# Gate, up and block three's up projections: one 512-column matmul for the rounded weights, and a sum of halves in the drain

### What is the reference?

```python
def second_block(x, w_in, ..., w_out, ln1_g, ln1_b, w_gate_up, w_down, ln2_g, ln2_b):
    ...
        x = layer_norm(alpha * x + mix, ln1_g[l], ln1_b[l])
        gu = jnp.einsum('bsd,df->bsf', x, w_gate_up[l])
        hid = jax.nn.silu(gu[..., :D_FF]) * gu[..., D_FF:]
        ffn = jnp.einsum('bsf,fd->bsd', hid, w_down[l])
        x = layer_norm(alpha * x + ffn, ln2_g[l], ln2_b[l])
    return x

def third_block(x, w_in, ..., w_out, ln1_g, ln1_b, w_up, w_down, ln2_g, ln2_b):
    ...
        x = layer_norm_3(ALPHA * x + jnp.einsum('bse,ed->bsd', mixed, w_out[l]), ln1_g[l], ln1_b[l])
        h = jnp.square(jax.nn.relu(jnp.einsum('bsd,df->bsf', x, w_up[l])))
        x = layer_norm_3(ALPHA * x + jnp.einsum('bsf,fd->bsd', h, w_down[l]), ln2_g[l], ln2_b[l])
    return x
```

### What does the change do?

In the three projections the activations and their remainder stand side by side in one tensor, `x_both`. For each block of 128 x 128 weights, the rounded weights meet both in one matmul of 512 columns, whose two halves fall into the two halves of a PSUM bank; a second matmul, of 256 columns, adds remainder of weights x rounded activations to the first half. A tile takes four banks instead of two, so that two tiles fill the eight. The halves are summed while draining: ScalarE copies the second half to SBUF, VectorE adds the first half to it, and then follow Silu and the multiplication, or Relu and Square, out of SBUF. The other projections keep three matmuls of 256 or 512 columns.

```diff
--- before.py
+++ after.py
@@ -197,8 +197,8 @@
         w_hi = sb("w_hi", [P, RING, CH, TW], F32R)
         w_lo = sb("w_lo", [P, RING, CH, TW], F32R)
         xT_at = free[0]
-        x_hi = sb("x_hi", [P, KT, S], F32R)
-        x_lo = sb("x_lo", [P, KT, S], F32R)
+        x_both = sb("x_both", [P, 2, KT, S], F32R)
+        x_hi, x_lo = x_both[:, 0], x_both[:, 1]
         xT = sb("xT", [P, 2 * KT, S], at=xT_at)
         xtok_at = free[0]
         xtok = sb("xtok", [P, 2, D])
@@ -309,6 +309,7 @@
         mm_ready, mm_used, vec_ready, act_ready = sem("mm_ready"), sem("mm_used"), sem("vec_ready"), sem("act_ready")
         fac_ready, fac_used = sem("fac_ready"), sem("fac_used")
         lam_landed, hid_ready = sem("lam_landed"), sem("hid_ready")
+        cross_out, gate_silu, up_whole, relu_done = (sem(k) for k in ("cross_out", "gate_silu", "up_whole", "relu_done"))
         conv_ready, silu_done, wide_order = sem("conv_ready"), sem("silu_done"), sem("wide_order")
         lm_ready, xp_ready, xs_ready, yp_ready, inv_ready = (sem(k) for k in (
             "lm_ready", "xp_ready", "xs_ready", "yp_ready", "inv_ready"))
@@ -581,6 +582,19 @@
                         pe.wait_ge(xTp_used, base + c + 1)
                     chunk(g + c, more)
                     x = src(c, s)
+                    if kind == "wide":
+                        for k in range(CH):
+                            for e in range(width // P):
+                                wv = [v[:, s, k, e * P:(e + 1) * P] for v in (w_hi, w_lo)]
+                                first = pe.matmul(ps[:, 4 * u + e, :].rearrange("p (h s) -> p h s", h=2), wv[0],
+                                                  x_both[:, :, c * CH + k, :], start=(c == 0 and k == 0), stop=False)
+                                last = pe.matmul(ps[:, 4 * u + e, 0:S], wv[1], x_hi[:, c * CH + k, :], start=False,
+                                                 stop=(c == chunks - 1 and k == CH - 1))
+                                if k == 0 and e == 0:
+                                    first.then_inc(w_used[(g + c - 1) % RING], 1)
+                        if c == chunks - 1:
+                            last.then_inc(tile_done[u], 1)
+                        continue
                     for k in range(CH):
                         for e in range(width // P if kind == "F" else 2):
                             go, end = c == 0 and k == 0, c == chunks - 1 and k == CH - 1
@@ -612,14 +626,14 @@
                     pe.wait_ge(tile_free[u], sec.tiles[u] + it)
                     tile(kind, u, sec.chunk(u, 0), sec.more(it), sec.chunks, src, width, side=side)
 
-            def project_opening(name, normed=True, side=None):
+            def project_opening(name, normed=True, side=None, kind="F"):
 
                 sec, base = plan[name], n.now(xTp_used)
                 transpose_x(range(4), normed)
                 for t, u, it in tiles_of(pe, sec, side is not None, opens=True):
                     first = isinstance(t, int) and t == 0
                     pe.wait_ge(tile_free[u], sec.tiles[u] + it)
-                    tile("F", u, sec.chunk(u, 0), sec.more(it), sec.chunks, stationary(x_hi, x_lo), TW,
+                    tile(kind, u, sec.chunk(u, 0), sec.more(it), sec.chunks, stationary(x_hi, x_lo), TW,
                          (normed, base) if first else None, None if first else side)
 
             def in_parts(parts):
@@ -1057,7 +1071,7 @@
             square_sums(d_sq, GD_H, 1)
 
             project("wout2", "T", in_parts(lambda c: 1 if c < 4 else c - 2))
-            project_opening("gu")
+            project_opening("gu", kind="wide")
             pe.wait_ge(h_primed, AHEAD)
             project("down2", "T", hidden)
 
@@ -1076,7 +1090,7 @@
                 at = MIXED[c] * CH
                 return [v[:, at:at + CH, :] for v in (y_hi, y_lo)]
             project("wout3", "T", mixed)
-            project_opening("up3")
+            project_opening("up3", kind="wide")
             pe.wait_ge(h_primed, 2 * AHEAD)
             project("down3", "T", hidden)
 
@@ -1385,16 +1399,22 @@
             pass_by("wo", unroll=True)
             ln_roots()
 
+            def cross_half(u):
+
+                act.activation(f_sg[:, u], ps[:, 4 * u:4 * u + 4, S:2 * S], ACT.Copy).then_inc(cross_out, 1)
+
             def hidden_gate(name, then):
 
                 sec = plan[name]
                 for t, u, it in tiles_of(act, sec, opens=True):
                     splits(sec, u, it, before=opening(t, then))
+                    act.wait_ge(tile_done[u], sec.tiles[u] + it + 1)
                     if u == 0:
-                        act.wait_ge(tile_done[0], sec.tiles[0] + it + 1)
                         act.wait_ge(tile_free[1], sec.tiles[1] + it)
-                        act.activation(f_sg[:, 0].rearrange("p a s -> p (a s)"),
-                                       ps[:, 0:2, :].rearrange("p a s -> p (a s)"), ACT.Silu).then_inc(tile_free[0], 1)
+                    cross_half(u)
+                    if u == 0:
+                        act.wait_ge(tile_free[0], sec.tiles[0] + it + 1)
+                        act.activation(f_sg[:, 0], f_sg[:, 0], ACT.Silu).then_inc(gate_silu, 1)
 
 
             for t, u, it in tiles_of(act, plan["cval"], True):
@@ -1483,10 +1503,11 @@
             for t, u, it in tiles_of(act, sec, opens=True):
                 splits(sec, u, it, before=opening(t, lambda: load_ln(I["ln2_g_3"], I["ln2_b_3"])))
                 act.wait_ge(tile_done[u], sec.tiles[u] + it + 1)
+                cross_half(u)
                 v = f_sg[:, u].rearrange("p a s -> p (a s)")
-                act.activation(v, ps[:, 2 * u:2 * u + 2, :].rearrange("p a s -> p (a s)"), ACT.Relu)\
-                   .then_inc(tile_free[u], 1)
                 act.wait_ge(tile_free[u], sec.tiles[u] + it + 1)
+                act.activation(v, v, ACT.Relu).then_inc(relu_done, 1)
+                act.wait_ge(relu_done, t + 1)
                 act.activation(hid[:, ds(4 * t, 4), :].rearrange("p a s -> p (a s)"), v, ACT.Square)\
                    .then_inc(hid_ready, 1)
             act.wait_ge(hid_ready, sec.n)
@@ -2154,15 +2175,23 @@
             over()
             layer_norm("wo")
 
+            def whole(u, count):
+
+                dve.wait_ge(cross_out, count)
+                return tt(f_sg[:, u], ps[:, 4 * u:4 * u + 4, 0:S], f_sg[:, u], ALU.add)
+
             def hidden_up(name):
                 sec = plan[name]
                 for t, u, it in tiles_of(dve, sec, opens=True):
                     splits(sec, u, it, before=opening(t))
-                    if u == 1:
-                        dve.wait_ge(tile_done[1], sec.tiles[1] + it + 1)
-                        dve.wait_ge(tile_free[0], sec.tiles[0] + it + 1)
-                        tt(hid[:, ds(4 * it, 4), :].rearrange("p a s -> p (a s)"), f_sg[:, 0].rearrange("p a s -> p (a s)"),
-                           ps[:, 2:4, :].rearrange("p a s -> p (a s)"), ALU.mult).then_inc(tile_free[1], 1)
+                    halves = whole(u, 2 * it + u + 1)
+                    if u == 0:
+                        halves.then_inc(tile_free[0], 1)
+                    else:
+                        halves.then_inc(up_whole, 1)
+                        dve.wait_ge(up_whole, it + 1)
+                        dve.wait_ge(gate_silu, it + 1)
+                        tt(hid[:, ds(4 * it, 4), :], f_sg[:, 0], f_sg[:, 1], ALU.mult).then_inc(tile_free[1], 1)
 
             sec = plan["cval"]
             for t, u, it in tiles_of(dve, sec, True):
@@ -2341,6 +2370,7 @@
             layer_norm("wout3")
             for t, u, it in tiles_of(dve, plan["up3"], opens=True):
                 splits(plan["up3"], u, it, before=opening(t))
+                whole(u, plan["gu"].n + t + 1).then_inc(tile_free[u], 1)
             prime_hidden("down3", 1)
             layer_norm("down3", hidden=True)
             normed_cols(2)
```

### Where does the old version spend its time?

The page is one execution under the profiler, slowest core; times in us unless marked ns, Lnnn a source line. Parts: engine busy times, 40 slices in busy tenths (PEclk is TensorE's granted clock), DMA queues, the critical chain, the costliest instruction groups (busy, mean ns, idle before and its releaser), DMA issues.

```text
span 3720.7 us, 60369 instructions
## 1 busy us (share of the span) xinstructions
PE 3504.9 (94%) x24552; PEld 3284.9 (88%) x24552; DVE 2229.5 (60%) x2903; ACT 1592.3 (43%) x1915; POOL 6.3 (0%) x9
## 2 busy tenths in 40 slices
PE   8999999999999875789999999989999999999998
PEld 8898999999889864768999998889999799997886
DVE  6667554544568967565444446776766644446776
ACT  4345544443433341133333345543445344445554
POOL 0000000000000000000000000000000000000000
PEclk9999999999999987999999999999999999999999
DMA  6455565565655530045666656654555566665554
GB/s 197 122 164 152 164 182 176 169 188 171 214 159 159 153 103 1 0 160 185 182 184 181 181 169 193 194 162 131 162 146 159 198 194 184 181 182 174 192 193 151
DMA packets 322580, 605.84 MB, mean 163 GB/s; under 512 B 28179, under 2 KB 42517, under 8 KB 321124
## 3 DMA queue, kind: packets, MB, share of 16 engines
q1 hardware_dynamic: 316036, 584.33, 52.2%
q10 hardware_dynamic: 6368, 19.01, 1.4%
HBM read 601.17 MB, written 2.10 MB: 162 GB/s over the span
## 4 chain that ended last, share of the span: by engine, by line
PE 85%; DVE 9%; issue 3%; ACT 2%; DMA 1%; DVEq 0%; SPq 0%; ACTq 0%
PE ps L565 26%; PE ps L567 26%; PE ps L566 26%; DVE arena L1515 2%; DVE w_lo L1509 1%; DVE xtok L1515 1%; PE ps L1024 1%; ACT w_hi L1109 1%; DVE arena L1509 1%; DVE arena L2251 1%; PE ps L1035 1%; PE ps L1032 1%; DMA ring<-in_w_in 1%; PE ps L737 0%; PE ps L868 0%
## 5 line engine op out<-in xcount | busy, mean ns | idle before, releaser
L1509 DVE TENSOR_TENSOR w_lo<-ring,w_hi 128x1024 fp32r<-128x1024 f32 (+2 forms) x1144 | 1372.0, 1202 | 1311.0 <-ACT w_hi L1109 1123.3
L1109 ACT ACTIVATE w_hi<-ring 128x1024 fp32r<-128x1024 f32 (+2 forms) x1144 | 1188.9, 1042 | 1735.8 <-PE ps L565 1665.1
L565 PE MATMUL ps<-x_hi,w_hi 128*128 128x256 f32 (+1 forms) x5584 | 1599.5, 286 | 30.8 <-DVE w_lo L1509 21.3
L566 PE MATMUL ps<-x_lo,w_hi 128*128 128x256 f32 (+1 forms) x5584 | 1589.9, 285 | 0.0
L567 PE MATMUL ps<-x_hi,w_lo 128*128 128x256 f32 (+1 forms) x5584 | 1589.3, 285 | 0.0
L565 PEld LDWEIGHTS ps<-x_hi,w_hi 128*128 128x128 f32 (+1 forms) x5584 | 1080.4, 193 | 38.6 <-DVE w_lo L1509 20.1
L566 PEld LDWEIGHTS ps<-x_lo,w_hi 128*128 128x128 f32 (+1 forms) x5584 | 1080.5, 193 | 0.9 <-issue 0.2
L567 PEld LDWEIGHTS ps<-x_hi,w_lo 128*128 128x128 f32 (+1 forms) x5584 | 1079.9, 193 | 0.4
L565 PE MATMUL ps<-w_hi,h_hi 128*128 128x512 f32 x864 | 338.1, 391 | 9.4 <-DVE h_lo L1509 9.4
L566 PE MATMUL ps<-w_lo,h_hi 128*128 128x512 f32 x864 | 337.6, 391 | 0.0
L567 PE MATMUL ps<-w_hi,h_lo 128*128 128x512 f32 x864 | 337.5, 391 | 0.0
(11 more groups left out here) (335 smaller groups left out, 2796.4 us busy)
## 6 DMA issues: line engine op xcount, KB each, us to landing
ring<-in_w_in SPq DMA_DIRECT2D x416, 512.0 KB, 3.6
ring<-in_w_down SPq DMA_DIRECT2D x216, 512.0 KB, 4.0
ring<-in_w_gate_up SPq DMA_DIRECT2D x176, 512.0 KB, 3.7
ring<-in_w_up SPq DMA_DIRECT2D x128, 512.0 KB, 3.7
ring<-in_w_out SPq DMA_DIRECT2D x64, 512.0 KB, 4.2
ring<-in_w_branch SPq DMA_DIRECT2D x36, 512.0 KB, 3.8
ring<-in_w_in SPq DMA_DIRECT2D x48, 384.0 KB, 3.2
ring<-in_w_o SPq DMA_DIRECT2D x32, 512.0 KB, 4.3
```

Source lines behind the costliest of these rows:

```text
L565: first = pe.matmul(out, left[0], right[0], start=start, stop=False)
L566: pe.matmul(out, left[0], right[1], start=False, stop=False)
L1109: last = act.activation(w_hi[:, s, :, 0:width], ring[:, s, :, 0:width], ACT.Copy)
L1509: return dve.tensor_tensor(o, a, b, op)
```

### How fast was the old version?

| what | value |
|---|---|
| median of 3 runs | 3724.96 us (3718.68 to 3727.08) |
| the profiled execution's own time | 3722.82 us |
| its span | 3720.7 us |
| TensorE matmul busy | 3504.9 us, 94% of the span, 24552 matmuls |
| VectorE busy | 2229.5 us, 60% |
| ScalarE busy | 1592.3 us, 43% |
| DMA | mean 163 GB/s |
| chain that ended last | PE 85%, DVE 9%, issue 3%, ACT 2%, DMA 1% |

### What happened to the run time?

New time over old: 0.9959, so close to no change.

| | before | after |
|---|---|---|
| median | 3723.33 us (3718.68 to 3727.08, 8 runs) | 3709.58 us (3698.66 to 3711.37, 8 runs) |
| span of the profiled execution | 3720.7 us | 3705.5 us |
| TensorE matmuls | 24552 | 22120 |

The ratio is 0.9959, with a 95% interval of 0.9950 to 0.9968: faster by 0.4%, about 15 us by the ratio; the two medians are 13.8 us apart. The forecast was 3698 us with a range of 3686 to 3716. The direction and the range held; the gain is a little over half of the 26.6 us that the sum gave.

What follows compares the result with a forecast made beforehand. TensorE was taken to bound the kernel where the change acts. Saving 31.6 us of matmul time and adding 5.0 us of exposed drain gave -26.6 us, hence 3698 us, between 3686 and 3716.

Steps and rivals of the forecast that it cites:

- the sum: Whole change: 31.6 us saved on TensorE's path less 5.0 us of exposed draining, -26.6 us.
- TensorE bounds these stages: Gate, up and block three's up: TensorE busy throughout at full clock, DMA engines busy for only 0.62 to 0.63.
- Each matmul carries about 13 ns beside its columns: Gate, up and block three's up: one matmul in three removed saves 13.0 ns in 2,432 places, 31.6 us.
- the alternation of lengths: In the changed stages: alternating 512- and 256-column matmuls could cost the 13 ns again; no separate chance given.
- the two-piece read of the activations: In the 512-column matmul: reading activations in two pieces could cost the 13 ns again; no separate chance given.
- The drain is hidden inside the stages: Inside stages: two PSUM buffers, 22 us tiles; drain and split take 6.6 us, before weights needed 8.3 us later.
- The drain is exposed at the two stage ends: At both stage ends: copy, add and hand-offs of 0.13 us add 2.5 us each, 5.0 us in all.
- The danger: Hand-offs stretch 6.6 us to 10.3; TensorE starves 2 us at each of 38 tiles: 76 us, giving 3774 us.
- the main term of the sum: Gate, up and block three's up: the matmul saving, 13.0 ns in 2,432 places, 31.6 us.

### Why the range held and the gain came out at little over half

The main cause of the measured outcome is that TensorE works off the same columns in fewer matmuls: three of 256 columns took 360.0 ns, one of 512 and one of 256 took 353.3 ns, in 2,432 places. That is 16.2 us, and the two stages became 15.7 us shorter from first to last product. The longer drain gave back 4.7 us at the two stage ends, so the change is worth 11.0 us by the two profiled executions.

The prediction went in five steps.

- TensorE bounds these stages. Held: after the change too it was busy in all of a 100 us window, and waited 0.6 us in all ahead of the 2,432 long matmuls.
- Each matmul carries about 13 ns beside its columns, and one in three goes away, so a place saves 13.0 ns, 31.6 us in all. This step was mis-sized: it measured 6.7 ns, and the stages 15.7 us. The two lengths had been timed each in a stream of its own (119.6 and 226.2 ns by the count in a window; 120.0 and 226.7 by the starts), and their sum (345.8; 346.7 by the starts) was taken for a stream that mixes them, which took 353.3. The prediction had named two ways to lose the whole saving, the alternation of lengths and the two-piece read of the activations: the first took half of it, the second nothing.
- The drain is hidden inside the stages. Held: with the new drain but three short matmuls the stages took 509.7 and 372.0 us, against 509.5 and 372.2 in the kernel before.
- The drain is exposed at the two stage ends, 5.0 us. Held: the waits there grew from 4.6 to 6.9 and from 5.4 to 7.8 us, by 4.7 us, and a kernel with that drain but three short matmuls had a median 4.5 us above that of the kernel before (ratio 1.0012, 1.0002 to 1.0021).
- The danger, a drain that holds up the weights so that TensorE starves for 2 us a tile. It did not come: TensorE waited those 0.6 us and no more.

The range held by its width: its upper end, 3716 us, asked for a gain of only 9 us, while the main term of the sum was twice what it measured.

That the mixing costs, and not the new operands, rests on changed kernels that differ from the change in one thing each. With the activations and their remainder side by side, so that the long matmul reads one run and not two, a pair took the same 353.3 ns. With every matmul of the two stages 512 columns long, on the same two-run reads and the same banks, each took 226.7 ns, as in the down projection. With short ones alone into those banks, the stages had their old length. And with the same matmuls in another order the cost shrank: four long ones and then four short ones took 1403 ns in place of four pairs' 1413, and eight and eight 2794 in place of 2827, where unmixed streams would give 1387 and 2773. Behind a change from short to long the distances were 234, 235, 229, 232, 231, 227 ns, so about five matmuls pass before the steady 226.7 is back; a change back to short gives only some 7 ns back, in a first distance of 113 against 120.

The Trainium skill, in "TensorE: Matmul & The Clock Gate", section "Back-to-back issue gap", says that in a stream of weight loads and matmuls the spacing is set by both, pipelined through a reorder window. The traces agree in so far as a matmul's own columns did not settle its distance to the next: it hung on its neighbours' lengths (353.3 ns for a pair, 346.7 from the two streams). That the weight load is what sets it they do not show. What inside the engine carries the disturbance over is not shown by these runs and stays open.

The two profiled executions differ by 15.2 us and the stages and their ends account for 11.0. The rest lies in parts that were not changed, and there the executions differ among themselves by about as much: the gate weights' first load came anywhere between 1670.5 and 1674.1 us. The kernel with activations and remainder side by side, whose stages and ends took the same as the change's within 0.3 us, had a median 10.8 us below that of the kernel before in its own comparison (3710.21 against 3720.98 us). So the change itself is better put at 11 us than at 15.

### What carries over to other kernels?

A per-matmul price read from a stream of one length holds in streams of one length: before summing prices for a stream that alternates lengths, look for such a stream in a trace, or expect to lose part of the gain. When short and long matmuls must both run, put like with like (here the two stages became another 6.7 us shorter with four and four, 10.6 us with eight and eight, though the whole kernel's times, 3702.64 and 3702.18 us, do not tell these two orders apart). A drain that becomes longer is priced at the ends of its stages, as long as its split of the next weights still comes in time.

### What did the runs show of the hardware that was not expected?

- In streams of one length, with a new weight load for each, a matmul took 120.0 ns at 256 columns and 226.7 ns at 512, constant to within a nanosecond or two over hundreds of them; the pair of both took 353.3 ns, 6.7 more than their sum.
- A long matmul that reads its 512 columns in two runs of 256 took no longer than one that reads a single run: 226.7 ns for each in streams of long ones, and 353.3 ns for the pair of a long and a short one either way.
